# Three VectorE operations in place of four in each step of a state-space scan

## The chip, the cores and the metric

The kernel runs on one core of a Trainium2 chip. The metric is the device time of one execution in microseconds. A core has five engines with queues of their own: TensorE (PE in the profile, with its weight loads as PEld), VectorE (DVE), ScalarE (ACT), GpSimd (POOL) and SyncE (SP, which here only issues transfers). They meet through semaphores: an instruction adds to one when it is done, and another waits until it has reached a value.

## What is computed

One inference step of a two-layer network on 128 context and 512 latent tokens of width 1024: layer 0 has windowed attention, layer 1 a bidirectional S5 state-space mixer, and a SwiGLU block follows each. The part that matters here is the S5 mixer. It keeps a complex state of 64 numbers for each of 64 channel groups and each of two directions, and runs the recurrence `s[k] = a * s[k-1] + b[k]` with complex `a` (diagonal):

```
a_re = mag * cos(lam_im * dt);  a_im = mag * sin(lam_im * dt)
s_re[k] = a_re * s_re[k-1] - a_im * s_im[k-1] + b_re[k]
s_im[k] = a_re * s_im[k-1] + a_im * s_re[k-1] + b_im[k]
y[k]    = Re(C . s[k])          # forward and backward, plus D*u, then GELU and a GLU
```

## The kernel before

All matrices are fp32 and split into a high and a low part, so each weight panel is multiplied three times. The program is written out by engine, by hand: each engine has one block of code, and the order in its queue is the order of that code. The work on TensorE goes in stages: `qkv`, attention, `wo`, a feed-forward block, `win` (the input projection of S5), the S5 mixer, `glu`, `wout` and a second feed-forward block.

The S5 mixer works on chunks of 8 tokens, 16 of the context and 64 of the latent tokens. It has four parts in this order:

- **Increments.** TensorE (L1697) makes each chunk's contribution to the state. ScalarE (L1747) and VectorE (L1749) copy it into the tile `ST`, which holds one slot for each chunk: 128 partitions (two directions by 64 state entries) by 2 (real, imaginary) by 64 groups.
- **The scan**, `run` in `dve_ssm` (L1813 to L1834), all on VectorE: slot after slot, `now = now + a * last`. For the first 16 steps the context's scan and the first 16 latent chunks are done in the same instructions (`n == 2`, 128x256 elements, written out once). The other 48 latent steps work on one slot (`n == 1`, 128x128 elements) in a hardware loop of 3 trips of 16 steps, whose addresses and wait values are kept in registers of VectorE's sequencer. `scan_t` is the semaphore that orders a step's operations.
- **Entering states.** When the scan is done, VectorE (L1761) and ScalarE (L1759) copy `ST` into `ENT`, for eight blocks `T` of 8 groups.
- **Outputs.** For each block TensorE multiplies the inputs by `TOEP` (L1717) and the entering states by `CPL` (L1719). These two matrices are loaded by SyncE (L1674, L1682), two blocks ahead; SyncE starts on them when its last loads of `in_w_ada` are issued.

During the scan TensorE does other work: 128 matmuls of the conditioning map (`pe_ada`, L572), as their weights arrive.

A step of the scan has four operations: two products, `t1 = last * AR` (L1827) and `t2 = last * AI` (L1828, written with real and imaginary parts exchanged), and two additions onto `now`, L1830 with `t1` and L1832 with `t2`. L1829, L1831 and L1833 are the waits: the first addition waits for `t1` alone, the second for the first addition and `t2`, the next step's first product for the second addition.

Of the kernel before, what the change touches and what calls it, by code (L numbers as in the profile page):

```python
# [15 lines left out]
ALU = mybir.AluOpType  # L16
# [3 lines left out]
P = 128  # L20
# [10 lines left out]
GROUPS = 64  # L31
# [112 lines left out]
def hybrid_step(nc, I, O):  # L144
    ctx = ExitStack()
    with ctx:
# [9 lines left out]
        def place(name, shape, dt=F32, at=None):  # L156

            size = int(np.prod(shape[1:])) * 4
            size = (size + 31) // 32 * 32
            where = top[0] if at is None else at  # L160
            t = nc.alloc_sbuf_tensor_at(name, shape, dt, offset=where)
            if at is None:
                top[0] += size
            return t, where + size

        def sb(name, shape, dt=F32):
            return place(name, shape, dt)[0]
# [19 lines left out]
        XH = sb("XH", [P, KT, TOK], F32R)  # L187
        xl_at = top[0]
        XL = sb("XL", [P, KT, TOK], F32R)
        AR, AI = sb("AR", [P, 2, GROUPS]), sb("AI", [P, 2, GROUPS])  # L190
        H0, FINS = sb("H0", [P, 2, GROUPS]), sb("FINS", [P, 2, GROUPS])
        common_end = top[0]

        HH, e = place("HH", [P, KT, TOK], F32R, at=common_end)
        HL, e = place("HL", [P, KT, TOK], F32R, at=e)
        GT, e = place("GT", [P, 2, TOK], at=e)
        HT, ffn_end = place("HT", [P, 2, TOK], at=e)

        ACC, e = place("ACC", [P, TOK], at=ffn_end - 4 * 4 * TOK)
        PIVOT, e = place("PIVOT", [P, TOK], at=e)  # L200
        SQA, _e = place("SQA", [P, 3, TOK], at=common_end + 12 * 4 * TOK)
        SQB, _e = place("SQB", [P, 3, TOK], at=xl_at + 4 * 4 * TOK)
        YT, e = place("YT", [P, 2, TOK], at=common_end + 2 * 4 * TOK)
        XM, e = place("XM", [P, 2, TOK], at=e)
        RSTD, e = place("RSTD", [P, TOK], at=e)
        RT, e = place("RT", [P, TOK], at=e)
        STD, ln_end = place("STD", [P, TOK], at=e)

        XN, e = place("XN", [P, 5, D], at=ln_end)
        SV, e = place("SV", [P, 2, P], at=e)  # L210
        ADA1, ada_end = place("ADA1", [P, SLOTS, 2, 4 * P], at=common_end)
        assert ada_end <= ln_end
        ADA2, e = place("ADA2", [P, SLOTS, 2, 4 * P], at=e)
        ADA3, e = place("ADA3", [P, SLOTS, 2, 4 * P], at=e)
# [4 lines left out]
        QKVT, e = place("QKVT", [P, 12, TOK], at=common_end)  # L219
        VN, e = place("VN", [P, 5, 2 * P], at=e)  # L220
        KR, e = place("KR", [P, 2, LAT], at=e)
        KCT, e = place("KCT", [P, 2, P], at=e)
        QR, e = place("QR", [P, 2, 4, P], at=e)
        S, e = place("S", [P, 8, 4 * P], at=e)
        PT, e = place("PT", [P, 4, 4, P], at=e)
        KN, _e = place("KN", [P, 2 * P], at=e - 4 * 2 * P)
        MASK, e = place("MASK", [P, 7 * P], at=e)
        ROPE, e = place("ROPE", [P, 2, LAT], at=e)
        SWAP, e = place("SWAP", [P, LAT], at=e)
        CK, e = place("CK", [P, 2 * P], at=e)  # L230
        CV, e = place("CV", [P, 2 * P], at=e)
        SINK, e = place("SINK", [P, HEADS], at=e)
        STAT, e = place("STAT", [P, 8, 8], at=e)
# [3 lines left out]
        KS, e = place("KS", [P, 15 * GCH], at=mt_at)  # L237
        KM, e = place("KM", [P, GCH], at=e)
        BB, e = place("BB", [P, 2, GROUPS, GCH], at=ffn_end)
        CT, e = place("CT", [P, 2, KT, P], at=e)  # L240
        POWX, e = place("POWX", [P, 2, 10, GROUPS], at=e)
        AC, e = place("AC", [P, 6, GROUPS], at=e)
        DB, g_at = place("DB", [P, ITEMS, GCH], at=e)
        G, bp_at = place("G", [P, 2, 2, 4, 10, GCH], at=g_at)
        BP, e = place("BP", [P, 4, 2, P], at=bp_at)
        W1, e = place("W1", [P, 4, 10, GCH], at=e)
        assert e <= nc.sbuf_usable_end, (e, nc.sbuf_usable_end)
        POW, e = place("POW", [P, 2, 9, GROUPS], at=bp_at)
        BW1, e = place("BW1", [P, GROUPS, GCH], at=g_at)
        BW2, e = place("BW2", [P, GROUPS, GCH], at=e)  # L250
        PW1, e = place("PW1", [P, 4 * GROUPS], at=e)
        PW2, e = place("PW2", [P, 4 * GROUPS], at=e)
        assert e <= bp_at
        LAM, e = place("LAM", [GROUPS, 2, 2, STATE], at=g_at)
        ZR, e = place("ZR", [GROUPS, P], at=e)
        ZI, e = place("ZI", [GROUPS, P], at=e)
        MAG, e = place("MAG", [GROUPS, P], at=e)
        SIN, e = place("SIN", [GROUPS, P], at=e)
        SINH, e = place("SINH", [GROUPS, P], at=e)
        T1, e = place("T1", [GROUPS, P], at=e)  # L260
        T2, e = place("T2", [GROUPS, P], at=e)
        T3, e = place("T3", [GROUPS, P], at=e)
        GM, e = place("GM", [GROUPS, 6, 2, STATE], at=e)
        LDT, e = place("LDT", [GROUPS, 2], at=e)
# [3 lines left out]
        ENT, e = place("ENT", [P, 4, 2, 8, NCHUNK], at=xh_at)  # L268
        YIN, e = place("YIN", [P, KT, TOK], at=xl_at)
        BTX, _e = place("BTX", [P, 3, 8, 2, P], at=xh_at)  # L270
        U8, e = place("U8", [P, GROUPS, NCHUNK], at=common_end)
        ST, st_end = place("ST", [P, TOK // CHUNK + 2, 2, GROUPS], at=common_end + 4 * KT * TOK)
        BT, e = place("BT", [P, 2, 8, 2, P], at=st_end)
        UT, _e = place("UT", [P, SLOTS, TOK], at=e)
        CPL, e = place("CPL", [P, 2, 2, 2, 4, P], at=st_end)
        TOEP, e = place("TOEP", [P, 2, 8, P], at=e)
        YC, _e = place("YC", [NCHUNK, CHUNK, P], at=e)
        SC1, e = place("SC1", [P, 2, 2, GROUPS], at=e)
        SC2, e = place("SC2", [P, 2, 2, GROUPS], at=e)
        BT_BUF = [BT[:, 0], BT[:, 1], BTX[:, 0], BTX[:, 1], BTX[:, 2]]  # L280
        assert xh_at + 4 * KT * TOK == xl_at
        FIN, e = place("FIN", [GROUPS, 2, P], at=e)
# [7 lines left out]
        GAIN, e = place("GAIN", [P, D], at=ffn_end)  # L290
        OFFSET, e = place("OFFSET", [P, D], at=e)
        OUTN, e = place("OUTN", [P, 5, D], at=e)
# [74 lines left out]
        def loop(eng, trips):  # L367
            return eng.Fori(0, trips) if trips > 1 else nullcontext(0)
# [1254 lines left out]
        def scan_views():  # L1623

            return [(FWD, slice(0, CCH), slice(1, 1 + CCH)), (FWD, slice(CCH, NCHUNK), slice(CCH + 2, CCH + 2 + LCH)),
                    (BWD, slice(0, CCH), slice(CCH, 0, -1)), (BWD, slice(CCH, NCHUNK), slice(CCH + 1 + LCH, CCH + 1, -1))]
# [174 lines left out]
        def dve_ssm():  # L1801
            v = nc.vector

            v_link(v.memset(ST[:, 0, :, :], 0.0))
            v_link(v.tensor_copy(ST[:, CCH + 1, :, :], H0[:, :, :]))
            for T in range(NB):
                scan_inputs(v, T, scan_views()[2:4], inc_v)
            v.wait_ge(inc_a, 2 * NB)
            v.wait_ge(inc_v, 2 * NB)

            both = ST[:, 0:2 * (CCH + 1)].rearrange("p (a s) r g -> p a s (r g)", s=CCH + 1)

            def run(trips, first, n, count0):  # L1813
                with loop(v, trips) as i:
                    for u in range(UN):
                        c = count0 + 4 * UN * i + 4 * u
                        s = first + UN * i + u
                        if n == 2:
                            last = both[:, :, bass.ds(s - 1, 1), :].rearrange("p a s (r g) -> p (a s) r g", r=2)
                            now = both[:, :, bass.ds(s, 1), :].rearrange("p a s (r g) -> p (a s) r g", r=2)  # L1820
                        else:
                            last, now = ST[:, bass.ds(s - 1, 1)], ST[:, bass.ds(s, 1)]
                        shape = [P, n, 2, GROUPS]
                        ar = AR[:, :, :].unsqueeze(1).to_broadcast(shape)
                        ai = AI[:, :, :].unsqueeze(1).to_broadcast(shape)
                        t1, t2 = SC1[:, 0:n], SC2[:, 0:n]
                        v.tensor_tensor(t1, last, ar, ALU.mult).then_inc(scan_t, 1)  # L1827
                        v.tensor_tensor(t2[:, :, ::-1, :], last, ai, ALU.mult).then_inc(scan_t, 1)  # L1828
                        v.wait_ge(scan_t, c + 1)  # L1829
                        v.tensor_tensor(now, now, t1, ALU.add).then_inc(scan_t, 1)  # L1830
                        v.wait_ge(scan_t, c + 3)  # L1831
                        v.tensor_tensor(now, now, t2, ALU.add).then_inc(scan_t, 1)  # L1832
                        v.wait_ge(scan_t, c + 4)  # L1833
                return count0 + 4 * UN * trips  # L1834

            UN = 16
            c = run(CCH // UN, 1, 2, 0)
            run((LCH - CCH) // UN, 2 * CCH + 2, 1, c)
            v.tensor_copy(FINS[:, :, :], ST[:, CCH, :, :]).then_inc(scan_done, 1)
            for T in range(NB):  # L1840
                entering(v, T, entering_views()[1::2], ent_v)
            dve_mods(3)
            for m in range(KT):
                v.wait_ge(gelu_hi, m + 1)
                v.tensor_tensor(XL[:, m, :], YIN[:, m, :], XH[:, m, :].bitcast(F32), ALU.subtract).then_inc(gelu_lo, 1)
# [275 lines left out]
```

## Time and profile before

| | |
|---|---|
| median of 3 runs | 1851.8 us (1847.51 to 1856.19) |
| the profiled execution's own time | 1850.16 us |
| its span in the trace | 1848.4 us |
| TensorE matmul busy | 1692.4 us, 92% of the span |
| VectorE busy | 963.3 us, 52% |
| ScalarE busy | 573.3 us, 31% |
| mean granted clock of TensorE | 0.945 |

The span is what the trace covers; the time is measured around it and is 1.8 us longer. Busy shares are averages over stages with different limits, so they say nothing yet of the stretch in which the scan runs. Times in the trace are microseconds from the start of the span.

### The profile page before, as it was taken

How to read it: one execution, taken by the hardware profiler on the slowest of the kernel's cores; microseconds unless marked ns; L12 is line 12 of the kernel's file. 1: busy time of each engine (PE TensorE's matmuls, PEld its weight loads, DVE VectorE, ACT ScalarE, POOL GpSimd, SP SyncE). 2: the span in 40 equal slices, each digit the busy share in tenths (PEclk: the TensorE clock that was granted, in tenths of full speed). 3: DMA queues.
4: the chain of work that ended last, by engine and by line, in shares of the span. 5: the costliest groups of instructions: out<-in, count | busy, mean ns of one | idle time of the engine just before them, and what ended most of it. 6: DMA issues, size and time to landing. Idle time of an engine off the chain costs nothing. (4 is left out here: it accounts for less than half of the span.)

```text
span 1848.4 us, 29536 instructions
## 1 busy us (share of the span) xinstructions
PE 1692.4 (92%) x11660; PEld 1558.7 (84%) x11660; DVE 963.3 (52%) x1732; ACT 573.3 (31%) x906; POOL 252.4 (14%) x257
## 2 busy tenths in 40 slices
PE   4996897979999999999899658999989999999996
PEld 2993345979999999999899118999989999999996
DVE  1427665787653675365954893232673232332338
ACT  3225554343222222222543113332253212221221
POOL 0000122222531153111022014000000000000000
PEclk8997999989999999999896679999989999999998
DMA  9422563313443344333266477232123322222212
GB/s 309 108 85 71 207 224 76 77 46 103 131 122 94 107 133 121 93 97 107 58 186 202 168 222 198 59 94 87 46 69 92 90 71 67 79 80 69 63 52 57
DMA packets 267743, 204.35 MB, mean 111 GB/s; under 512 B 27000, under 2 KB 232816, under 8 KB 267632
## 3 DMA queue, kind: packets, MB, share of 16 engines
q1 hardware_dynamic: 235776, 160.09, 29.6%
q10 hardware_dynamic: 25040, 29.70, 5.1%
q0 software_dynamic: 6816, 12.99, 3.0%
q8 instruction: 81, 1.33, 0.3%
q14 instruction: 30, 0.25, 0.0%
HBM read 178.10 MB, written 24.64 MB: 110 GB/s over the span
## 5 line engine op out<-in xcount | busy, mean ns | idle before, releaser
L491 PE MATMUL PS<-XH,WH 128*128 128x320 f32 x2112 | 487.8, 312 | 20.5 <-DVE XL L1029 7.8
L491 PE MATMUL PS<-XL,WH 128*128 128x320 f32 x2112 | 485.2, 311 | 0.0
L491 PE MATMUL PS<-XH,WL 128*128 128x320 f32 x2112 | 484.6, 311 | 0.0
L491 PEld LDWEIGHTS PS<-XH,WH 128*128 128x128 f32 x2112 | 356.4, 190 | 22.1 <-issue 10.6
L456 ACT ACTIVATE WH<-RAW 128x1024 fp32r<-128x1024 f32 x188 | 198.4, 1057 | 557.0 <-PE PS L491 555.7
L491 PEld LDWEIGHTS PS<-XL,WH 128*128 128x128 f32 x2112 | 356.9, 190 | 0.0
L491 PEld LDWEIGHTS PS<-XH,WL 128*128 128x128 f32 x2112 | 356.7, 190 | 0.0
L710 DVE TENSOR_TENSOR HT<-PS,GT 128x640 f32<-128x640 f32 x52 | 42.9, 824 | 420.0 <-PE PS L491 417.9
L461 DVE TENSOR_TENSOR WL<-RAW,WH 128x1024 fp32r<-128x1024 f32 x188 | 245.9, 1333 | 3.8 <-ACT WH L456 2.8
L491 PE MATMUL PS<-HH,WH 128*128 128x320 f32 x832 | 191.1, 311 | 0.0
L491 PE MATMUL PS<-HH,WL 128*128 128x320 f32 x832 | 189.9, 309 | 0.0
L491 PE MATMUL PS<-HL,WH 128*128 128x320 f32 x832 | 189.8, 309 | 0.0
L491 PEld LDWEIGHTS PS<-HH,WH 128*128 128x128 f32 x832 | 139.8, 188 | 0.5
L491 PEld LDWEIGHTS PS<-HL,WH 128*128 128x128 f32 x832 | 139.7, 188 | 0.0
L491 PEld LDWEIGHTS PS<-HH,WL 128*128 128x128 f32 x832 | 139.2, 188 | 0.0
L572 PE MATMUL PS<-RAW,SC 128*32 128x512 f32 x336 | 92.7, 714 | 36.0 <-DMA RAW<-in_w_ada 32.6
L803 DVE SCALAR_TENSOR_TENSOR X<-PS,MODS,X 128x64 f32 (+3 forms) x112 | 38.3, 401 | 132.8 <-PE PS L491 132.8
L572 PEld LDWEIGHTS PS<-RAW,SC 128*32 128x32 f32 x336 | 16.4, 120 | 102.1 <-issue 49.9
L687 ACT ACTIVATE GT<-PS 128x640 f32<-128x640 f32 x52 | 36.6, 705 | 205.7 <-PE PS L491 200.9
L828 DVE SCALAR_TENSOR_TENSOR X<-PS,MODS,X 128x64 f32<-128x64 f32 (+3 forms) x112 | 38.2, 401 | 44.2 <-PE PS L491 44.0
L1561 POOL TENSOR_TENSOR BP<-BB,POWX 128x512 f32<-128x512 f32 x16 | 17.0, 1062 | 319.1 <-DMA b_scratch<-BP 263.9
L1322 PE MATMUL PS<-IDENT,S 128*128 128x128 f32 x240 | 38.3, 297 | 18.4 <-DVE S L1237 11.1
(257 smaller groups left out, 1789.5 us busy)
## 6 DMA issues: line engine op xcount, KB each, us to landing
RAW<-in_ffn_w SPq DMA_DIRECT2D x120, 512.0 KB
RAW<-in_w_ada SPq DMA_DIRECT2D x84, 512.0 KB
c_scratch<-G ACTq DMA_DIRECT2D x32, 256.0 KB, 3.4
b_scratch<-BP ACTq DMA_DIRECT2D x16, 512.0 KB, 2.6
RAW<-in_ssm_w_glu SPq DMA_DIRECT2D x16, 512.0 KB
CPL<-c_scratch SPq DMA_DIRECT2D x8, 1024.0 KB, 5.5
ADA<-in_w_ada SPq DMA_DIRECT2D x12, 512.0 KB
RAW<-in_ffn_w SPq DMA_DIRECT2D x16, 384.0 KB
```

The lines of the kernel that those rows point to most:

```text
L456: nc.scalar.activation(WH[:, u], RAW[:, u], ACT.Copy).then_inc(hi_ready, 1)
L461: nc.vector.tensor_tensor(WL[:, u], RAW[:, u], WH[:, u].bitcast(F32), ALU.subtract).then_inc(lo_ready, 1)
L491: ins = nc.tensor.matmul(PS[:, 2 * u + h, 0:HALF], w[:, u, k, :], m[:, k, HALF * h:HALF * h + HALF], start=start, stop=stop)
L572: ins = nc.tensor.matmul(PS[QUAD * u:QUAD * u + QUAD, bank, :], SC[:, 2 * u + k, :], ADA_BUF[group if group < GROUPS_IN[0] else 0][:, u, k ...
L687: nc.scalar.activation(by_half(GT[:, c, :]), halves(4 * c), func).then_inc(silu_done, 1)
L710: nc.vector.tensor_tensor(by_half(HT[:, c, :]), halves(4 * c + 2), by_half(GT[:, c, :]), ALU.mult).then_inc(psum_free, 2)
L803: ins = nc.vector.scalar_tensor_tensor(out=dst, in0=src, scalar=col[:, s:s + 1], in1=dst, op0=ALU.mult, op1=ALU.add)
L828: ins = v.scalar_tensor_tensor(out=dst, in0=src, scalar=col[:, s:s + 1], in1=dst, op0=ALU.mult, op1=ALU.add)
L1322: ins = nc.tensor.transpose(PS[:, 4 + j % 2, P * k:P * k + P], S[:, 4 * (t % 2) + j, P * k:P * k + P], IDENT[:, :])
L1561: pchain.link(g.tensor_tensor(out[0], bb[0], pw[0], ALU.mult))
```

## The change

The two products become one operation of twice the width: `last` is read twice (a step of zero over a new axis) against `ARI`, which holds `AR` and `AI` side by side, and the result goes to `t`, with `t[:, :, 0]` for `last * AR` and `t[:, :, 1]` for `last * AI`. The exchange of real and imaginary parts, which was in the second product's write, is now in the second addition's read. The first addition waits for the product, the second for the first, the next product for the second. The step counts 3 on `scan_t`, not 4.

```diff
-        AR, AI = sb("AR", [P, 2, GROUPS]), sb("AI", [P, 2, GROUPS])
+        ARI = sb("ARI", [P, 2, 2, GROUPS])
+        AR, AI = ARI[:, 0], ARI[:, 1]
...
-        SC1, e = place("SC1", [P, 2, 2, GROUPS], at=e)
-        SC2, e = place("SC2", [P, 2, 2, GROUPS], at=e)
+        SC1, e = place("SC1", [P, 2, 2, 2 * GROUPS], at=e)
...
-                        c = count0 + 4 * UN * i + 4 * u
+                        c = count0 + 3 * UN * i + 3 * u
...
-                        shape = [P, n, 2, GROUPS]
-                        ar = AR[:, :, :].unsqueeze(1).to_broadcast(shape)
-                        ai = AI[:, :, :].unsqueeze(1).to_broadcast(shape)
-                        t1, t2 = SC1[:, 0:n], SC2[:, 0:n]
-                        v.tensor_tensor(t1, last, ar, ALU.mult).then_inc(scan_t, 1)
-                        v.tensor_tensor(t2[:, :, ::-1, :], last, ai, ALU.mult).then_inc(scan_t, 1)
+                        t = SC1[:, 0:n]
+                        v.tensor_tensor(t, last.rearrange("p n r g -> p n (r g)").unsqueeze(2).to_broadcast([P, n, 2, 2 * GROUPS]),
+                                        ARI.rearrange("p t r g -> p t (r g)").unsqueeze(1).to_broadcast([P, n, 2, 2 * GROUPS]),
+                                        ALU.mult).then_inc(scan_t, 1)
+                        t = t.rearrange("p n t (r g) -> p n t r g", r=2)
                         v.wait_ge(scan_t, c + 1)
-                        v.tensor_tensor(now, now, t1, ALU.add).then_inc(scan_t, 1)
+                        v.tensor_tensor(now, now, t[:, :, 0], ALU.add).then_inc(scan_t, 1)
+                        v.wait_ge(scan_t, c + 2)
+                        v.tensor_tensor(now, now, t[:, :, 1, ::-1, :], ALU.add).then_inc(scan_t, 1)
                         v.wait_ge(scan_t, c + 3)
-                        v.tensor_tensor(now, now, t2, ALU.add).then_inc(scan_t, 1)
-                        v.wait_ge(scan_t, c + 4)
-                return count0 + 4 * UN * trips
+                return count0 + 3 * UN * trips
```

In VectorE's queue a step of the loop (`n == 1`, the second of a trip) stands so before the change. `SC_141` is `SC1` (t1), `SC_142` is `SC2` (t2); a row `ISA` or `REGISTER_ALU` is an instruction that the sequencer does by itself, on its registers.

```order
L1827 TENSOR_TENSOR SC_141<-ST,AR 128x128 [waits s5_scan_t]
L1828 TENSOR_TENSOR SC_142<-ST,AI 128x2x64
L1829 REGISTER_ALU
L1830 ISA [waits s5_scan_t]
L1830 TENSOR_TENSOR ST<-ST,SC_141 128x128
L1831 REGISTER_ALU
L1832 TENSOR_TENSOR ST<-ST,SC_142 128x128 [waits s5_scan_t]
L1833 REGISTER_ALU
```

And so after it, with `SC_140` for the one tile `t`:

```order
L1824 TENSOR_TENSOR SC_140<-ST,ARI 128x256 [waits s5_scan_t]
L1828 REGISTER_ALU
L1829 ISA [waits s5_scan_t]
L1829 TENSOR_TENSOR ST<-ST,SC_140 128x128
L1830 REGISTER_ALU
L1831 TENSOR_TENSOR ST<-ST,SC_140 128x128 [waits s5_scan_t]
L1832 REGISTER_ALU
```

The sequencer's own instructions are as many as before. In both, the wait of the first addition stands on the `ISA` row ahead of it, not on the addition. Before, a second product that waits for nothing stands between the first product and that `ISA` row; after, nothing that VectorE computes does.

In the 16 steps that are written out (`n == 2`) a step of VectorE's queue has no register instructions. Before:

```order
L1827 TENSOR_TENSOR SC_141<-ST,AR 128x256 [waits s5_scan_t]
L1828 TENSOR_TENSOR SC_142<-ST,AI 128x2x2x64
L1830 TENSOR_TENSOR ST<-ST,SC_141 128x2x128 [waits s5_scan_t]
L1832 TENSOR_TENSOR ST<-ST,SC_142 128x2x128 [waits s5_scan_t]
L1827 TENSOR_TENSOR SC_141<-ST,AR 128x256 [waits s5_scan_t]
```

After:

```order
L1824 TENSOR_TENSOR SC_140<-ST,ARI 128x512 [waits s5_scan_t]
L1829 TENSOR_TENSOR ST<-ST,SC_140 128x2x128 [waits s5_scan_t]
L1831 TENSOR_TENSOR ST<-ST,SC_140 128x2x128 [waits s5_scan_t]
L1824 TENSOR_TENSOR SC_140<-ST,ARI 128x512 [waits s5_scan_t]
L1829 TENSOR_TENSOR ST<-ST,SC_140 128x2x128 [waits s5_scan_t]
```

Before, one operation in four starts without a wait on the one in front of it; after, every operation waits for the one in front. Nothing else in the program changes place.

## Rows read from the trace of the kernel before

**Rows 1.** What TensorE waited for, 1015 to 1200 us, longest in total first.
```profile
engine line waited for: us in total, times, longest us
PE PS L572 <- DMA RAW<-in_w_ada: 27.0, 13, 4.2
PE PS L1717 <- DMA TOEP<-k_scratch: 7.9, 4, 3.6
PE PS L1717 <- DVE ENT L1761: 6.5, 1, 6.5
```

**Rows 2.** Timeline around the end of the scan, all engines.
```profile
start us, us, engine line op out<-in xcount [idle before <-releaser]
1097.61 0.59 PE L572 MATMUL PS<-RAW,SC 128*32 128x512 f32 x1
...
1101.17 0.29 DVE L1832 TENSOR_TENSOR ST<-ST,SC 128x128 f32 x1
1101.67 0.23 DVE L1839 COPY FINS<-ST 128x128 f32<-128x128 f32 x1 [0.21 <-DVE ST L1832]
1101.81 5.46 DVE L1761 COPY ENT<-ST 64x1024 f32<-64x1024 f32 x4
...
1104.70 0.69 PE L1717 MATMUL PS<-TOEP,U 128*80 128x128 f32 x2 [6.49 <-DVE ENT L1761]
```

**Rows 3.** Line L1674, its last issue for the first output block.
```profile
L1674 SPq DMA_DIRECT2D TOEP<-k_scratch x1: 302/302/302, 1094.7 to 1094.7; - x1
...
DMA to landing us min/median/max: 8.3/8.3/8.3
```

**Rows 4.** Groups of VectorE's instructions by line and shape, 1021.8 to 1101.8 us.
```profile
line engine op names shapes xcount | busy us, mean ns | idle before us <-releasers
L1830 DVE TENSOR_TENSOR ST<-ST,SC 128x128 f32 x48 | 14.1, 293 | 0.0
L1832 DVE TENSOR_TENSOR ST<-ST,SC 128x128 f32 x48 | 14.0, 293 | 1.6
L1827 DVE TENSOR_TENSOR SC<-ST,AR 128x128 f32<-128x128 f32 x48 | 14.0, 292 | 3.0 <-DVE ST L1832 1.5
L1828 DVE TENSOR_TENSOR SC<-ST,AI 128x128 f32<-128x128 f32 x48 | 13.6, 284 | 0.0
L1832 DVE TENSOR_TENSOR ST<-ST,SC 128x256 f32<-128x256 f32 x16 | 6.8, 425 | 0.5
L1827 DVE TENSOR_TENSOR SC<-ST,AR 128x256 f32<-128x256 f32 x16 | 6.8, 424 | 0.6
```

**Rows 5.** Timeline of VectorE: one step of the loop (`n == 1`) and the next one's start.
```profile
1066.84 0.29 DVE L1827 TENSOR_TENSOR SC<-ST,AR 128x128 f32<-128x128 f32 x1
1067.05 0.28 DVE L1828 TENSOR_TENSOR SC<-ST,AI 128x128 f32<-128x128 f32 x1
1067.29 0.29 DVE L1830 TENSOR_TENSOR ST<-ST,SC 128x128 f32 x1
1067.62 0.29 DVE L1832 TENSOR_TENSOR ST<-ST,SC 128x128 f32 x1
1067.94 0.29 DVE L1827 TENSOR_TENSOR SC<-ST,AR 128x128 f32<-128x128 f32 x1
```

**Rows 6.** Timeline of VectorE: one written-out step (`n == 2`) and the next one's start.
```profile
1021.87 0.42 DVE L1827 TENSOR_TENSOR SC<-ST,AR 128x256 f32<-128x256 f32 x1
1022.21 0.42 DVE L1828 TENSOR_TENSOR SC<-ST,AI 128x256 f32<-128x256 f32 x1
1022.54 0.42 DVE L1830 TENSOR_TENSOR ST<-ST,SC 128x256 f32<-128x256 f32 x1
1023.00 0.42 DVE L1832 TENSOR_TENSOR ST<-ST,SC 128x256 f32<-128x256 f32 x1
1023.46 0.43 DVE L1827 TENSOR_TENSOR SC<-ST,AR 128x256 f32<-128x256 f32 x1
```

**Rows 7.** Line L1830 in that loop step, 1066.84 to 1067.60 us; DVEq is VectorE's sequencer.
```profile
engine op xcount: duration ns min/median/max, first and last start us, forms
L1830 DVEq FUSED_REGOPS  x1: 69/69/69, 1067.2 to 1067.2; - x1
L1830 DVE TENSOR_TENSOR ST<-ST,SC x1: 293/293/293, 1067.3 to 1067.3; 128x128 f32 x1
```

**Rows 8.** Line L1165, an fp32 product of 512 columns in the attention.
```profile
L1165 DVE TENSOR_TENSOR SWAP<-SWAP,ROPE x10: 692/693/694, 143.6 to 287.5; 128x512 f32<-128x512 f32 x10
```

**Rows 9.** Busy time by stretch; PEclk is TensorE's granted clock as a share.
```profile
core 0: us, PE busy (x) PEld busy (x) DVE busy (x) ACT busy (x) POOL busy (x), PEclk, DMA share, GB/s
1104.70:1110.90 6.20, 6.20 (x30) 6.20 (x31) 6.08 (x5) 2.62 (x5) 3.86 (x4) 0.51 0.45 73
1111.00:1118.20 7.20, 7.20 (x69) 7.20 (x68) 4.44 (x4) 2.51 (x3) 5.07 (x5) 1.00 0.58 180
1170.00:1848.00 678.00, 657.25 (x4428) 654.36 (x4428) 270.59 (x399) 178.44 (x210) 1.13 (x2) 0.98 0.24 70
```

## The prediction

> **What bounds the kernel now.** The page's shares say little here (TensorE 92%, VectorE 52%), since the change touches one stretch of 80 us. So the first question is whether the end of the scan is waited for. I read the waits of TensorE around the S5 mixer [rows 1]: most of its idle time there is for `in_w_ada` weights during the scan, but one wait of 6.5 us ends on VectorE's `ENT`, the copy that follows the scan. The timeline [rows 2] shows that wait: TensorE's last conditioning matmul ends at 1098.2 us, the scan's last addition at 1101.46, `FINS` is copied, two `ENT` copies follow, and TensorE starts the first output block at 1104.70. So each microsecond by which the scan ends later goes into TensorE's wait in full. Earlier is another matter. The last `TOEP` transfer of that block is issued at 1094.7 and lands 8.3 us later [rows 3], at 1103.0, so a faster scan can bring at most 1104.7 - 1103.0 = 1.7 us.
>
> Is the shift given back later? The later loads of `TOEP` and `CPL` are issued when an earlier output block is done, so they move along. Behind 1170 us TensorE is busy for 657 of 678 us [rows 9]: no pool of waiting that could swallow some microseconds. I take a shift of the scan's end as a shift of the kernel's end, one to one.
>
> **What a step costs now.** By the groups [rows 4] the four operations of a loop step last 292, 284, 293 and 293 ns, 1162 in sum. But a step takes 1.10 us (1066.84 to 1067.94 in [rows 5]), so the durations overlap somewhere. The starts tell where: t2 starts 0.21 us after t1, although t1 lasts 0.29. It needs nothing from t1, so its beginning runs under t1's end. Additions that wait for the operation in front start 0.33 and 0.32 us after it: the full duration and some 33 ns more (the idle column of [rows 4]: 1.6 us over 48). Waiting for the operation in front thus costs 0.12 us more than following it freely.
>
> The first addition is a case of its own. It starts 0.24 us after t2, which it doesn't wait for; it waits for t1. That wait stands on a register instruction of the sequencer, 69 ns long [rows 7]: it starts at 1067.2, when t1 is over (1066.84 + 0.292 = 1067.13), and the addition at 1067.29 follows it. From the end of t1 to the start of the addition that is 0.16 us, and t2 runs in just this time. The register work is nearly hidden now.
>
> **What the change removes and adds.** It removes 64 operations, one per step, and 64 short starts behind an operation that isn't waited for. It widens 64 products. It adds no instruction to the sequencer, but takes from between the product and the register instruction the one operation that covered it.
>
> Loop steps (48). The product has 256 columns; products of that width last 424 ns [rows 4], 132 more than 292. The release of the first addition is the same chain as before, product's end, register instruction, addition. So the addition starts 132 ns later than now: 0.45 + 0.13 = 0.58 us after the product's start, in place of 0.45. The other two starts (0.33 and 0.32) stay, both being waits on an addition of unchanged width. The step goes from 1.10 to 1.23 us: 48 x 0.132 = **+6.3 us**.
>
> Written-out steps (16). There are no register instructions. Now t1 to t2 is 0.34 us, t2 to the first addition 0.33, the other two 0.46 each, 1.59 in sum [rows 6]. After, the product has 512 columns; the trace has an fp32 product of that width, 693 ns [rows 8]. With the 33 ns of a wait the addition starts 0.726 us after it, against 0.67: 16 x 0.056 = **+0.9 us**.
>
> The exchange in a read in place of a write, and `last` read twice by a step of zero, I cost at nothing: t2 with its exchanged write takes 284 ns beside 292, and t1 at 256 columns already reads `AR` with a step of zero. If the exchanged read cost the 9 ns by which those two differ, that would be 64 x 9 ns, 0.6 us, in either direction. `AR` and `AI` side by side fill the same bytes and are written by the same copies.
>
> Sum: 6.3 + 0.9 = +7.2 us. The unknown is the price of the register instruction with no cover. Its lower bound is nothing beyond an ordinary wait: the addition would start 0.424 + 0.033 = 0.457 us after the product, +0.012 a step, 0.6 + 0.9 = +1.5 us. The upper is the 0.16 us measured from t1's end. I take the upper one: in the trace the addition started behind the register instruction, not behind t2, for without one (written-out steps) the start after t2 is 0.01 us shorter than t1 to t2, and here it is 0.03 longer.
>
> **A rule that speaks for the change.** By the fixed part of an operation the opposite would follow: 424 - 292 = 132 ns for 128 columns leaves 160 ns that don't depend on the width, and one operation fewer saves them once a step [rows 4]. The Trainium skill says so ("VectorE: DVE Perf Modes", "Rules for kernel authors"): in chained VectorE operations reduce the number of operations and not the semaphores, as the pipeline is emptied after each anyway. By that rule the scan would shrink by 64 x 0.16 = 10.2 us, by my sum it grows by 7.2. The starts in [rows 5] don't bear it out: an operation that waits for nothing starts 0.12 us sooner than one that waits, so a wait isn't free here.
>
> **The rivals.**
> - *The register instruction stays cheap.* It is fetched while the wider product runs, and the addition starts as after any wait: +1.5 us, 1851.8 + 1.5 = 1853.3. Against it: the sequencer starts it only when t1 is over. Chance 0.13.
> - *Fewer operations win.* Each pays its 160 ns whatever it waits for, the scan ends up to 10.2 us sooner, and the first output block starts when `TOEP` has landed: -1.7 us, 1850.1. It decides from the point where the loop product releases the first addition in under 0.45 us, which is hardly more than the 0.424 it lasts. Against it speak the starts of 0.21 and 0.33. Chance 0.08.
> - *The later start falls into a worse phase of TensorE's clock.* After a wait it runs at the lower level (1.2 GHz) for a while: 30 matmuls in 6.2 us at a granted 0.51, then 69 in 7.2 us at 1.00 [rows 9], so such a stretch costs 6.2 - 30 x 7.2 / 69 = 3.1 us. The output blocks wait for transfers several times [rows 1], and not each wait brings a slow stretch. One more with the shift gives 7.2 + 3.1 = +10.3 us, 1862.1; one less, +4.1. For it: TensorE's idle time ahead of the first block doubles. Against it: that block starts at the lower level already. Chance 0.17.
>
> **How the numbers follow.** Against the profiled execution's own time the sum is 1850.2 + 7.2 = 1857.4. The median of the runs is 1.6 us above that execution, and what is measured after will be a median too, so I forecast 1851.8 + 7.2 = **1859.0 us**, with chance 0.62; by itself this case spans 1856 to 1862. The range has to take in the cheap register instruction (1853.3) and the slow stretch (1862.1), and some 2 us by which medians of a few runs move: 1851 to 1864. It leaves out the case in which fewer operations win, and tails.
>
> Half a per cent, 9.3 us, is about what a measurement of this kernel can tell from no change. The likeliest case, +0.39%, lies below it, so I call it no measurable change though I expect a loss. Slower by more than that: most of the clock's case (0.15) and the upper tail of the likeliest (0.10), 0.25. Faster by over 0.5% isn't within reach with 1.7 us to gain: 0.02 for the spread of runs. The rest is 0.73.
>
> **What would show it.** Right: in the loop the product lasts some 424 ns and the first addition starts about 0.58 us after it; a step takes 1.23 us; written-out steps take 1.65; from the first product to the last addition the scan lasts about 87 us, not 79.6; TensorE's wait for `ENT` grows from 6.5 to some 14 us; VectorE's busy time falls all the same. Wrong: a loop step at or under 1.10 us, a product of 256 columns off 424 ns by more than 20, the first addition under 0.50 us after the product, or a kernel's end that moves by much less or more than the scan's end, which would be the transfers of the output blocks or the clock.

## The result

The changed kernel takes 1857.0 us (median of 20 runs, 1853.36 to 1863.03); the kernel before takes 1852.2 us (median of 20). The ratio is 1.0025, with a 95% interval of 1.0015 to 1.0035: a loss of 4.8 us, 2.8 to 6.5 by the interval. It is smaller than the half per cent that the prediction takes as the least that a measurement of this kernel can tell, but the whole interval lies on the side of a loss. The profiled execution took 1857.4 us, with a span of 1855.6, 7.2 us more than that of before.

The page's first part, with the engines' busy times:

```profile
span 1855.6 us, 29472 instructions
PE 1690.5 (91%) x11660; PEld 1556.1 (84%) x11660; DVE 961.1 (52%) x1668; ACT 573.3 (31%) x906; POOL 248.0 (13%) x257
```

VectorE executes 64 instructions fewer and is busy for 2.2 us less, yet the kernel is longer. What has grown is not work but waiting. The waits of TensorE from 1015 to 1200 us, to be laid beside [rows 1]:

```profile
engine line waited for: us in total, times, longest us
PE PS L572 <- DMA RAW<-in_w_ada: 28.7, 15, 4.1
PE PS L1717 <- DVE ENT L1761: 14.7, 1, 14.7
PE PS L1717 <- DMA TOEP<-k_scratch: 6.3, 3, 3.1
```

The one wait for `ENT` went from 6.5 to 14.7 us. Its cause is in VectorE's groups by line and shape during the scan, the counterpart of [rows 4] (busy time and mean duration, then the idle time ahead of the group):

```profile
L1824 DVE TENSOR_TENSOR SC<-ST,ARI 128x256 f32<-128x256 f32 x48 | 20.4, 426 | 3.2 <-DVE ST L1831 1.7
L1829 DVE TENSOR_TENSOR ST<-ST,SC 128x128 f32 x48 | 14.1, 293 | 7.4 <-DVE SC L1824 7.4
L1831 DVE TENSOR_TENSOR ST<-ST,SC 128x128 f32 x48 | 14.0, 292 | 1.6
L1824 DVE TENSOR_TENSOR SC<-ST,ARI 128x512 f32<-128x512 f32 x16 | 11.1, 692 | 0.6
```

Ahead of the loop's first addition VectorE now stands idle for 7.4 us in all, 0.15 us in each of 48 steps; before, that column said 0.0 for it. The other two gaps hardly changed: 1.6 us ahead of the second addition, as before, and 3.2 us in place of 3.0 ahead of the product, the turns of the loop included. The step itself, in VectorE's timeline, and under it the sequencer's register instruction of that step:

```profile
1066.90 0.43 DVE L1824 TENSOR_TENSOR SC<-ST,ARI 128x256 f32<-128x256 f32 x1
1067.48 0.29 DVE L1829 TENSOR_TENSOR ST<-ST,SC 128x128 f32 x1 [0.15 <-DVE SC L1824]
1067.81 0.29 DVE L1831 TENSOR_TENSOR ST<-ST,SC 128x128 f32 x1
1068.14 0.43 DVE L1824 TENSOR_TENSOR SC<-ST,ARI 128x256 f32<-128x256 f32 x1
```

```profile
L1829 DVEq FUSED_REGOPS  x1: 69/69/69, 1067.4 to 1067.4; - x1
```

The product ends at 1067.33, the register instruction starts at 1067.4, and the addition at 1067.48, 0.58 us after the product's start. A step takes 1.24 us in place of 1.10 [rows 5]. A written-out step takes 1.65 in place of 1.59 [rows 6]:

```profile
1022.88 0.69 DVE L1824 TENSOR_TENSOR SC<-ST,ARI 128x512 f32<-128x512 f32 x1
1023.61 0.42 DVE L1829 TENSOR_TENSOR ST<-ST,SC 128x256 f32<-128x256 f32 x1
1024.07 0.43 DVE L1831 TENSOR_TENSOR ST<-ST,SC 128x256 f32<-128x256 f32 x1
1024.53 0.69 DVE L1824 TENSOR_TENSOR SC<-ST,ARI 128x512 f32<-128x512 f32 x1
```

From its first product to its last addition the scan lasts 1109.93 - 1022.88 = 87.05 us, against 79.59 before. The timeline at its end, the counterpart of [rows 2]:

```profile
1109.64 0.29 DVE L1831 TENSOR_TENSOR ST<-ST,SC 128x128 f32 x1
1110.14 0.23 DVE L1838 COPY FINS<-ST 128x128 f32<-128x128 f32 x1 [0.21 <-DVE ST L1831]
1110.29 4.09 DVE L1761 COPY ENT<-ST 64x1024 f32<-64x1024 f32 x3
...
1113.17 0.69 PE L1717 MATMUL PS<-TOEP,U 128*80 128x128 f32 x2 [14.66 <-DVE ENT L1761]
```

The path behind the scan is the same as before: TensorE starts 3.03 us after the copy of `FINS` does (3.03 before too).

### The profile page after: what moved, and what is told of

Same layout as the page of the kernel before. It is cut to its first block and busy times, and to the rows that moved or that the text cites. A ratio compares the mean times of both kernels' runs of the same rounds, so it can differ in the third digit from the quotient of the medians.

```text
span 1855.6 us, 29472 instructions
## 1 busy us (share of the span) xinstructions
PE 1690.5 (91%) x11660; PEld 1556.1 (84%) x11660; DVE 961.1 (52%) x1668; ACT 573.3 (31%) x906; POOL 248.0 (13%) x257
```

## The experiments

Two things had to be settled. First, whether the register instruction with nothing to cover it is the price of the change, or the wide product and the exchanged read. Second, why the median rose by 4.8 us when the scan grew by 7.5. Ratios are to the kernel before, run on the same chip.

**Taking the cover away from four operations.** The order and the number of operations are those of before; the first addition waits for both products.

```diff
-                        v.wait_ge(scan_t, c + 1)
+                        v.wait_ge(scan_t, c + 2)
                         v.tensor_tensor(now, now, t1, ALU.add).then_inc(scan_t, 1)
```

> The kernel before with four operations, but the first addition waits for both products. Exposed register instruction: in the loop the addition starts 0.284 + 0.15 us after t2, so a step takes 0.21 + 0.43 + 0.33 + 0.32 = 1.30 us in place of 1.10; in the written-out steps it starts 0.418 + 0.033 after t2, 1.71 us in place of 1.59. The scan grows by 48 x 0.20 + 16 x 0.12 = 11.5 us to 91.1, the time by 0.62% if it passes on one to one, by 0.41% if a third is given back. If a wait cost nothing and the number and width of operations were all, the scan would stay at 79.6 us and the time at that of before.

Ratio 1.0057 (1.0039 to 1.0075). The timeline of VectorE shows one loop step:

```profile
1065.04 0.29 DVE L1827 TENSOR_TENSOR SC<-ST,AR 128x128 f32<-128x128 f32 x1
1065.25 0.28 DVE L1828 TENSOR_TENSOR SC<-ST,AI 128x128 f32<-128x128 f32 x1
1065.69 0.29 DVE L1830 TENSOR_TENSOR ST<-ST,SC 128x128 f32 x1 [0.15 <-DVE SC L1828]
1066.02 0.29 DVE L1832 TENSOR_TENSOR ST<-ST,SC 128x128 f32 x1
1066.34 0.29 DVE L1827 TENSOR_TENSOR SC<-ST,AR 128x128 f32<-128x128 f32 x1
```

The same 0.15 us of idle time appears, with four narrow operations and the exchange in the write. A step takes 1.30 us and the scan 91.2 us (1023.06 to 1114.25), as worked out (91.1). So the gap belongs neither to the wide product nor to the exchanged read, but to the wait that has no other operation beside it. On what a longer scan passes on, this ratio says nothing: its interval holds 0.62% (in full) and 0.41% (a third given back).

**Taking the register instruction off the path.** The changed kernel gets a small copy between the two additions of a loop step. It reads one column of the next slot, so the address of that slot is made there.

```diff
...
                         v.tensor_tensor(now, now, t[:, :, 0], ALU.add).then_inc(scan_t, 1)
+                        if ahead:
+                            v.tensor_copy(SCP[:, 0:1], ST[:, bass.ds(s + 1, 1)][:, 0, 0, 0:1]).then_inc(scan_t, 1)
                         v.wait_ge(scan_t, c + 2)
...
```

The cut lines make the tile `SCP` (its column 0 takes the copy) and count the copy on `scan_t`; `ahead` holds in each loop step but the last of a trip.

> The changed kernel with one more small copy in each loop step but the last of a trip, between the two additions: it reads one column of the next slot, so that the register instruction for that slot's address runs there, with no wait on it, and the first addition of the next step carries its wait itself. If the exposed register instruction is the price, the addition starts 0.46 us after the product in 45 of 48 steps, a step takes 1.12 us in place of 1.235, and the scan some 81.6 us, so the time is some 2 us above before. If the price lies in the wide product or the exchanged read, the scan stays at 87.0 us or grows by the copies.

Ratio 1.0005 (0.9990 to 1.0019). One loop step in the timeline, and the sequencer's row:

```profile
1065.11 0.42 DVE L1826 TENSOR_TENSOR SC<-ST,ARI 128x256 f32<-128x256 f32 x1
1065.57 0.29 DVE L1831 TENSOR_TENSOR ST<-ST,SC 128x128 f32 x1
1065.78 0.15 DVE L1833 COPY SCP<-ST 128x1 f32 x1
1065.90 0.29 DVE L1835 TENSOR_TENSOR ST<-ST,SC 128x128 f32 x1
1066.23 0.43 DVE L1826 TENSOR_TENSOR SC<-ST,ARI 128x256 f32<-128x256 f32 x1
```

```profile
L1833 DVEq FUSED_REGOPS  x1: 69/69/69, 1065.6 to 1065.6; - x1
```

The first addition follows the product after 0.46 us, and the step is down from 1.24 to 1.12 us, though VectorE executes one operation more in it. The register instruction is as long as ever, 69 ns. It runs while the first addition runs, and the copy that brings it there fits into the time in which the second addition waits. The scan takes 81.6 us (1024.90 to 1106.53), as worked out, in place of 87.05. That is the price of the register instruction found and taken away; the 2 us that are left over the scan of before are those of the wider written-out steps and of some 0.02 us in each loop step.

**Writing all steps out, with three operations and with four.** The hardware loop becomes three calls with constant addresses, in each of the two kernels.

```diff
-            run((LCH - CCH) // UN, 2 * CCH + 2, 1, c)
+            for k in range((LCH - CCH) // UN):
+                c = run(1, 2 * CCH + 2 + UN * k, 1, c)
```

> The changed kernel with all 48 loop steps written out: addresses and wait values are constants, there are no register instructions and no loop turns. If the exposed register instruction is the price, a step takes 0.457 + 0.33 + 0.32 = 1.11 us, the loop's turns (1.4 us in sum) go too, and the scan takes 16 x 1.65 + 48 x 1.11 = 79.7 us, as long as before; the time is that of before. If the price lies in the wide product or the exchanged read, the step stays near 1.23 us and the scan near 85.6 us.

Ratio 0.9992 (0.9979 to 1.0005). From the first product to the copy of `FINS` the scan takes 79.78 us (1026.86 to 1106.64), as in the kernel before (79.80). One step with three operations:

```profile
1064.34 0.43 DVE L1824 TENSOR_TENSOR SC<-ST,ARI 128x256 f32<-128x256 f32 x1
1064.80 0.29 DVE L1829 TENSOR_TENSOR ST<-ST,SC 128x128 f32<-128x128 f32 x1
1065.12 0.29 DVE L1831 TENSOR_TENSOR ST<-ST,SC 128x128 f32<-128x128 f32 x1
1065.45 0.43 DVE L1824 TENSOR_TENSOR SC<-ST,ARI 128x256 f32<-128x256 f32 x1
```

> The kernel before with all 48 loop steps written out. Without register instructions the first addition starts 0.20 to 0.21 us after t2 in place of 0.24, a step takes 1.07 us, and the loop's turns (1.4 us) go: scan 16 x 1.59 + 48 x 1.07 = 76.8 us, 2.8 us less. The first output block then waits for its last TOEP transfer, so the kernel gains at most 1.7 us (0.09%); without that floor it would gain 2.8 us.

Ratio 0.9981 (0.9967 to 0.9995). One step with four operations:

```profile
1065.09 0.29 DVE L1827 TENSOR_TENSOR SC<-ST,AR 128x128 f32<-128x128 f32 x1
1065.30 0.28 DVE L1828 TENSOR_TENSOR SC<-ST,AI 128x128 f32<-128x128 f32 x1
1065.50 0.28 DVE L1830 TENSOR_TENSOR ST<-ST,SC 128x128 f32<-128x128 f32 x1
1065.82 0.29 DVE L1832 TENSOR_TENSOR ST<-ST,SC 128x128 f32<-128x128 f32 x1
1066.14 0.29 DVE L1827 TENSOR_TENSOR SC<-ST,AR 128x128 f32<-128x128 f32 x1
```

Without any register instruction three operations take 1.11 us a step and four take 1.05. So one operation fewer doesn't pay even then (the written-out steps of the first 16, 1.65 against 1.59 us, say the same): two narrow products and the start of the addition take 0.41 us, one wide product and a wait 0.46. Of the four operations two start without a wait on the one in front, not one as the section on the change counts: t2, and the first addition, which waits for t1. The change gives up both starts, and the register instruction makes that small loss larger. The four-operation kernel written out lies ahead of both kernels of this study by its point estimate. A second series was to show whether its gain stops at the 1.7 us of the transfers:

> The kernel before with all loop steps written out, again: scan some 3.5 us shorter. Gain 1.7 us (0.09%) by the floor of the TOEP transfers as read from one profile, 3.5 us (0.19%) if the first series was right.

Again 0.9981 (0.9961 to 1.0001): 3.5 us by the point estimates of both series, with intervals that hold 1.7 as well, the second no gain at all too. The trace settles what the times leave open. Here is what the first output block had to wait for in the first series' profile: the copy of `FINS`, the last of VectorE's two `ENT` copies for that block, the block's last `TOEP` transfer (the counterpart of [rows 3]) and its first matmul:

```profile
1099.92 0.23 DVE L1840 COPY FINS<-ST 128x128 f32<-128x128 f32 x1
1101.48 1.38 DVE L1761 COPY ENT<-ST 64x1024 f32<-64x1024 f32 x1
...
L1674 SPq DMA_DIRECT2D TOEP<-k_scratch x1: 303/303/303, 1096.2 to 1096.2; - x1
...
DMA to landing us min/median/max: 8.0/8.0/8.0
...
1104.20 0.71 PE L1717 MATMUL PS<-TOEP,U 128*80 128x128 f32 x2 [4.09 <-DVE ENT L1761]
```

The view names `ENT`, but VectorE's two copies for the block are done at 1102.86, ScalarE's two earlier, and the transfer lands at 1096.2 + 8.0 = 1104.2, just when the block starts. In the second series' profile it is the same: the transfer issued at 1100.9 lands 8.3 us later, the block starts at 1109.16. So the transfers do stop the gain. The block starts 4.28 and 3.79 us after the copy of `FINS` does, not 3.03.

**How far a faster scan could help.** 32 of the 48 loop steps are left out.

```diff
-            run((LCH - CCH) // UN, 2 * CCH + 2, 1, c)
+            run(1, 2 * CCH + 2, 1, c)
```

> The kernel before with 32 of the 48 loop steps left out (the later latent chunks keep their increments in place of their states). The scan ends 35 us sooner. If the first output block has its floor in the TOEP transfers, the kernel gains 1.7 us; if these transfers land sooner once nothing else is late, at most 6.5 us, the wait that begins with the end of the conditioning matmuls; if the scan were the only thing in the way, 35 us.

Ratio 0.9978 (0.9963 to 0.9992): 4 us for a scan that is 37 us shorter. Two waits of TensorE, 1080 to 1110 us:

```profile
PE PS L1717 <- DMA TOEP<-k_scratch: 5.0, 1, 5.0
PE PS L572 <- DMA RAW<-in_w_ada: 4.4, 2, 3.7
```

The first output block now waits for `TOEP`, as its floor was read. That floor isn't a fixed 1.7 us: the block starts 80.7 us after the scan's start, against 82.8 in the kernel before, 2.1 us sooner; in the two written-out profiles it starts 2.5 and 3.0 us sooner (80.37 and 79.87). And the kernel before, run again (below), has the last `TOEP` transfer issued at 1091.1 and landed 8.4 us later, 78.9 us after the scan's start (1020.59), where [rows 3] has 81.1. Its first output block starts at 1103.42, so in that execution some 4 us could have been gained. A scan that is some 2 to 4 us shorter has taken what there is.

**Does a delay pass on in full?** The scan stays as it was; additions on scratch that wait for each other stand between it and the copy of `FINS`.

```diff
+            for _k in range(23):
+                v_link(v.tensor_tensor(SC1[:, 0], SC1[:, 0], SC2[:, 0], ALU.add))
             v.tensor_copy(FINS[:, :, :], ST[:, CCH, :, :]).then_inc(scan_done, 1)
```

> The kernel before, its scan unchanged, with 23 additions on scratch, each waiting for the one in front, between the scan and the copy of FINS: 23 x 0.326 = 7.5 us, the same delay as that of the three-operation scan. If a delay of the scan's end passes on in full, the time grows by 7.5 us (0.40%). If some 2.3 us of any such delay are given back behind the scan, it grows by some 5.2 us (0.28%), as the changed kernel does. If it grows in full, the shortfall belongs to the three-operation form or to the spread of runs.

> As four_late23 with 46 additions, 15.0 us. In full: 0.81%. If a fixed 2.3 us of any delay is given back: 12.7 us, 0.69%. If a third is: 10 us, 0.54%.

With 23 additions the ratio is 1.0045 (1.0026 to 1.0064), with 46 it is 1.0076 (1.0050 to 1.0102). In full would be 1.0040 and 1.0081. The delays are as long as planned: the copy of `FINS` starts 87.3 us after the scan's start with 23 additions and 94.8 with 46, against 79.8, and TensorE 3.03 us after it in both. The point estimates show no discount, but the intervals hold one too: 0.28% (2.3 us given back) lies in the first, 0.69% and 0.54% in the second.

**The two kernels again.** The changed kernel and that of before were run unchanged.

> The changed kernel once more, for a second profile and more times. If the scan's end passes to the kernel's end one to one, the time is some 7.2 us (0.39%) above before, with the output blocks as long as before (65.5 us from the first output matmul to the first glu matmul, give or take a slow stretch of the clock). If a third of it is given back behind the scan, the time is again some 4.8 us (0.26%) above, the scan is again 87.0 us long, and the profile shows where a stretch behind it is some 2.5 us shorter.

> The changed kernel for the third time, beside the delays on the same chip: 7.4 us (0.40%) if the delay of the scan's end passes on in full, 5 us (0.27%) if the shortfall of the two series so far is real.

> The kernel before once more, for a second profile: scan 79.6 us, time within 0.15% of before. How far its stretches behind the scan differ from those of the first profile tells how much of a difference between single profiles means nothing.

The changed kernel came to 1.0031 (1.0015 to 1.0046) and 1.0033 (1.0013 to 1.0053), that of before to 1.0001 (0.9989 to 1.0014). From the first output matmul to the first `glu` matmul the three profiles of the changed kernel take 64.6, 63.9 and 65.8 us, the two of before 65.5 and 63.5, and the two with added additions 63.5 and 63.3. This stretch is not shorter in the changed kernel by more than it differs between executions of one kernel. The same holds for all that follows, from the first output matmul to the end of the span (the profile of before, the second one of before, and the three of the changed kernel):

```profile
core 0: us, PE busy (x) PEld busy (x) DVE busy (x) ACT busy (x) POOL busy (x), PEclk, DMA share, GB/s
1104.70:1848.40 743.70, 711.74 (x4886) 707.74 (x4886) 291.12 (x419) 203.03 (x243) 26.42 (x32) 0.97 0.29 80
1103.42:1845.20 741.78, 709.90 (x4886) 705.88 (x4886) 291.20 (x419) 203.28 (x243) 27.88 (x32) 0.97 0.29 80
1113.17:1855.60 742.43, 709.82 (x4886) 706.08 (x4886) 291.00 (x419) 203.02 (x243) 17.34 (x24) 0.97 0.29 79
1112.36:1853.40 741.04, 708.38 (x4886) 704.63 (x4886) 291.07 (x419) 202.96 (x243) 17.35 (x24) 0.97 0.29 79
1112.35:1855.60 743.25, 710.44 (x4886) 706.43 (x4886) 291.01 (x419) 202.92 (x243) 17.35 (x24) 0.97 0.29 79
```

The means are 742.7 us before and 742.2 after, 0.5 us apart, and the two of before differ by 1.9. TensorE stands idle in it for 32.0 and 31.9 us before and for 32.6 to 32.8 after, so no waiting has swallowed a part of the shift.

## Why the prediction was right, and what was off

The median lies in the forecast range and 2 us from its middle case. That alone says little, as the range also holds the cheap register instruction (1853.3) and a slow stretch more (1862.1). What speaks for the mechanism are the rows of a step and the experiments on them.

*What a step costs.* Right, nearly to the digit. Wide products of 426 and 692 ns (424 and 693 taken), the first addition 0.58 us after its product, steps of 1.24 and 1.65 us, a scan of 87 us, a wait for `ENT` of 14.7 us. The register instruction took the upper of its two bounds, as chosen: the gap of 0.15 us in the changed kernel, in four operations without cover, and its disappearance when the address is made earlier all say the same. The rival of the cheap register instruction fell with that.

*The exchanged read and the doubled `last`.* Right to cost nothing: the addition with the exchanged read (L1831) lasts 292 ns, the one without 293, and the product that reads `last` twice 426 ns, where a product of that width took 424.

*Fewer operations win.* This rival fell twice: in the loop, and written out, where three operations take 0.06 us a step more than four. By the Trainium skill ("VectorE: DVE Perf Modes", "Rules for kernel authors") the number of operations is to be reduced and not the semaphores; the traces here disagree, since an operation that waits for nothing starts 0.21 us after a 0.29 us one, and a waiting one 0.33 us after.

*The shift of the kernel's end.* Here the size is off. The forecast was +7.2 us, one to one with the scan; the first series has +4.8 us with an interval that ends at 6.5, the other two, by their ratios, +5.7 and +6.1 with intervals that hold 7.2 (the medians of the third are 7.5 us apart). Weighted by their intervals the three give 0.28% (0.20 to 0.35, an estimate), where a scan longer by 7.5 us would be 0.40%; that speaks against chance alone. But the profiles show nothing that is given back: the output blocks start 90.3 us after the scan's start in all three of the changed kernel and 82.8 us after it in both of before, and the rest is as long as before. Their spans are 1848.4 and 1845.2 us before against 1855.6, 1853.4 and 1855.6 after, 8 us apart on average. That is more than the medians differ, as the two profiled executions of before lay 2.0 and 4.1 us under the median of their series (1852.2 and 1851.1), those of the changed kernel by 0.5 us on average. The prediction's own ground, 657 busy us of 678, was no proof: it left 21 us of idle time behind 1170 us. A pure delay of the same length cost 0.45%, three operations 0.25 to 0.33%, and the intervals overlap. Whether some 2 us really come back in the three-operation form, or three series lie low by chance, stays open.

*The clock's rival* said that one slow stretch more or less would come with the shift. The stretch from the first output matmul to the first `glu` matmul varies by 2.0 us between the two profiles of before and by 1.9 among the three of the changed kernel. TensorE's granted clock in the 66 us from that first matmul is 0.89 and 0.91 before and 0.91, 0.94 and 0.91 after. So no profile of the changed kernel shows a slow stretch more, and what one less would bring back is no larger than the spread of a kernel with itself.

*The 1.7 us at most* for a gain were read from one profile, and taken for a bound of the kernel. The mechanism is right: in three profiles with a shorter scan the first output block starts when its last `TOEP` transfer has landed. The number is that of one execution: by the block's start the gain is 2.1, 2.5 and 3.0 us in these, some 4 us were to be had in the second profile of before, and the times have a point estimate of 4 us (1.5 to 6.8) when most of the scan is left out.

## What to carry to other kernels

In a chain of short VectorE operations (0.29 and 0.42 us here) count starts, not operations: one that waits for nothing begins under the end of the one in front, and merging it away can turn a free start into a waiting one. Look at what carries a wait in the built order: where it is a register instruction of a loop, its work starts only when the wait ends, and it needs either another operation beside it or an address that is made earlier. And before asking how much shorter a chain may become, ask when the next thing it releases is ready anyway, and ask more than one profile: here that moment lay 81.1 us behind the scan's start in one execution and 78.9 in another of the same kernel.

## What the runs showed of the hardware that was not expected

A register instruction of 69 ns that carries a wait made 0.15 us of idle time here, from the end of the awaited operation to the start of the next, against 33 ns where the operation carries the wait itself. Adding an operation to the step (a copy of one column, 147 ns) made the step 0.12 us shorter, since the copy and the register work both ran under other waits.
